# Forgetting attention and state-space steps by pairs of heads on halves of the array

### Which function is being tuned?

```python
def forgetting_attention(q, k, v, f_pre):      # 8 heads, d = 64
    F = cumsum(log_sigmoid(f_pre))
    logits = q @ k.T * d ** -0.5 + F[:, None] - F[None, :]     # causal
    return softmax(logits) @ v

def ssd(x, dt_a, bm, cm):                      # 8 heads, 64 channels, state 128
    # the chunked scan equals, for each head, over the 512 positions:
    w[t, s] = exp(cs[t] - cs[s]) * (cm[t] . bm[s])             # s <= t; cm.bm shared by 4 heads
    y[t] = sum_s w[t, s] * (x[s] * dt[s])

y = rms_norm((ssd(...) + d_skip * x) * silu(z))
```

### What was edited?

The padding goes: keys, values and the scaled state-space values are stored without zeros, and the memsets that cleared them are removed. Forgetting attention gets a loop of its own. It issues the logits of two heads together, each float32 product on 64 rows of the array (partitions 0 to 63 and 64 to 127); then the bfloat16 parts of both. Transposes come four steps after the logits, and the value products of two heads, alternating over the source tiles, each write 64 partitions of the same bank, seven and six steps after their logits. Four banks instead of three hold logits, one instead of two the outputs; eight buffers instead of four hold the probabilities, four instead of three the transposed ones. The last pair goes through its tiles from the widest to the narrowest. The state-space steps are ordered by pair, tile, head; their value products, too, are issued for two heads on two halves of the array's columns, five and four steps behind, with eight buffers instead of three for the products. The state-space stage now issues four more half-tile parts of the output projection (eight instead of four), the attention stage four more (ten instead of six); both from earlier steps on. The z pieces come in steps of 6 instead of 7.

```diff
@@ -205,15 +205,14 @@
...
-        fq, fk = arena[:, 36:40, :], arena[:, 40:48, :]
-        fv = arena[:, 48:56, :].rearrange("p (t a) n -> p t (a n)", a=2).rearrange("p t (h d) -> p t h d", h=FOX_HEADS)
+        fq, fk, fv = arena[:, 36:40, :], arena[:, 40:44, :], arena[:, 48:52, :]
...
-        xpad = arena[:, 36:44, :].rearrange("p (t a) n -> p t (a n)", a=2).rearrange("p t (h d) -> p t h d", h=SSM_HEADS)
+        xv = arena[:, 36:40, :]
...
@@ -326,31 +325,34 @@
...
-                          q=xbc[:, 6 + h // 4, j * P:], v=xpad[:, j, h, :], num=h // 2 % 2, first=j == 0 and h % 2 == 0,
+                          q=xbc[:, 6 + h // 4, j * P:], v=xv[:, j, 64 * h:64 * h + 64], num=h // 2 % 2, first=j == 0, side=slice(64 * (h % 2), 64 * (h % 2) + 64),
...
-                          last=j == TILES - 1 and h % 2 == 1, out=h // 2)
-                     for h in range(SSM_HEADS) for j in range(TILES)]
-        SSM_SLOTS = len(ssm_steps) + 2
+                          last=j == TILES - 1, out=h // 2)
+                     for c in range(SSM_HEADS // 2) for j in range(TILES) for h in (2 * c, 2 * c + 1)]
+        SSM_SLOTS = len(ssm_steps) + 5
...
-            return arena[:, 47 + n % 3, 0:SEQ - ssm_steps[n]["j"] * P]
+            return arena[:, (40, 41, 42, 43, 47, 48, 49, 54)[n % 8], 0:SEQ - ssm_steps[n]["j"] * P]
...
-        Z_STEP = 7
-        z_pieces = {Z_STEP * j + x: [(j, k) for k in ks] for j in range(4) for x, ks in enumerate(((0, 1), (2,), (3,), (4,), (5,), (6,), (7,)))}
+        Z_STEP = 6
+        z_pieces = {Z_STEP * j + x: [(j, k) for k in ks] for j in range(4) for x, ks in enumerate(((0, 1), (2,), (3,), (4, 5), (6,), (7,)))}
...
-        pair_done = {8 * c + 9: c for c in range(4)}
-        square_sum = {21: 0, 24: 1, 29: 2}
-
-        fox_steps = [dict(w=(i + 1) * P, q=fq[:, h // 2, i * P:(i + 1) * P], k=fk[:, h, 0:(i + 1) * P],
-                          more=[(spread_rows(0, h), parts(0, 1)[0:72, 0:(i + 1) * P], 0, (i + 1) * P), (idb[:], mqb[:], i * P, (i + 1) * P)],
-                          v=[fv[:, j, h, :] for j in range(i + 1)], ob=c % 2, oc=i * P, start=h % 2 == 0, stop=h % 2 == 1,
-                          claim=i == 0 and h % 2 == 0, last=i == TILES - 1 and h % 2 == 1, o=c, dst=4 + c)
-                     for c in range(4) for i in range(TILES) for h in (2 * c, 2 * c + 1)]
+        pair_done = {8 * c + 12: c for c in range(4)}
+        square_sum = {23: 0, 26: 1, 33: 2}
+
+        def fox_tiles(c):
+            return range(TILES) if c < 3 else range(TILES - 1, -1, -1)
+
+        fox_steps = [dict(w=(i + 1) * P, q=fq[64 * e:64 * e + 64, c, i * P:(i + 1) * P], k=fk[64 * e:64 * e + 64, c, 0:(i + 1) * P],
+                          more=[(spread_rows(0, 2 * c + e), parts(0, 1)[0:72, 0:(i + 1) * P], 0, (i + 1) * P), (idb[:], mqb[:], i * P, (i + 1) * P)],
+                          v=[fv[:, j, 128 * c + 64 * e:128 * c + 64 * e + 64] for j in range(i + 1)], ob=1, oc=i * P, side=slice(64 * e, 64 * e + 64),
+                          claim=i == fox_tiles(c)[0], last=i == fox_tiles(c)[-1] and e == 1, o=c, dst=4 + c)
+                     for c in range(4) for i in fox_tiles(c) for e in (0, 1)]
...
@@ -358,9 +360,10 @@
...
-        for steps, work in ((fox_steps, arena[:, 24:31, :]), (dsa_steps, arena[:, 48:55, :])):
-            for n, st in enumerate(steps):
-                st["ps"], st["ts"] = work[:, n % 4, :], work[:, 4 + n % 3, :]
+        for n, st in enumerate(fox_steps):
+            st["ps"], st["ts"], st["lb"] = arena[:, 24 + n % 8, :], arena[:, 44 + n % 4, :], (2, 3, 4, 0)[n % 4]
+        for n, st in enumerate(dsa_steps):
+            st["ps"], st["ts"], st["lb"] = arena[:, 48 + n % 4, :], arena[:, 52 + n % 3, :], 2 + n % 3
...
@@ -572,7 +575,7 @@
...
-                            b = 4 + n % 2
+                            b = 4 + n // 2 % 2
...
@@ -582,23 +585,26 @@
...
                         z_piece(j, k)
-                    if n >= 2:
-                        k, st = n - 2, ssm_steps[n - 2]
+                    if n % 2 and n >= 5:
+                        pair = [(n - 5, ssm_steps[n - 5]), (n - 4, ssm_steps[n - 4])]
+                        st = pair[0][1]
                         if st["first"]:
...
                             pe.wait_ge(vector_out, vector_at.find("xp", st["out"]))
-                        pe.wait_ge(vector_out, vector_at.find("ssd", "p", k))
-                        m = nc.tensor.matmul(bank[st["num"]][:, st["j"] * P:], st["v"], ssm_p(k), start=st["first"], stop=st["last"])
-                        m.then_inc(tensor_out, tensor_at.next("ssd", "pv", k))
+                        for k, st in pair:
+                            pe.wait_ge(vector_out, vector_at.find("ssd", "p", k))
+                        for k, st in pair:
+                            m = nc.tensor.matmul(bank[st["num"]][st["side"], st["j"] * P:], st["v"], ssm_p(k), start=st["first"], stop=st["last"])
+                        m.then_inc(tensor_out, tensor_at.next("ssd", "pv", n - 4))
+                        tensor_at.mark("ssd", "pv", n - 5)
                         if st["last"]:
...
                         add_squares(square_sum[n])
-                    if n >= SSM_SLOTS - 2:
-                        for half in (0, 1):
-                            out1_part(n - SSM_SLOTS + 2, 3, half)
+                    if 27 <= n < 35:
+                        out1_part((n - 27) // 2, 3, (n - 27) % 2)
...
@@ -679,6 +682,49 @@
...
+
+            def paired_attention(between):
+
+                N = len(fox_steps)
+                for n in range(N + 6):
+                    if 4 <= n < N + 4:
+                        k, st = n - 4, fox_steps[n - 4]
+                        b = 5 + k % 2
+                        claim(b)
+                        pe.wait_ge(vector_out, vector_at.find("fox", "p", k))
+                        for j in range(st["w"] // P):
+                            m = nc.tensor.transpose(bank[b][:, j * P:(j + 1) * P], st["ps"][:, j * P:(j + 1) * P], ident)
+                        m.then_inc(tensor_out, tensor_at.next("fox", "t", k))
+                        reader[b] = (SCALAR, ("fox", "pt", k))
+                    if n % 2 == 0 and n < N:
+                        if n % 8 == 0:
+                            pe.wait_ge(vector_out, vector_at.find("read", "fq", n // 8))
+                            pe.wait_ge(scalar_out, scalar_at.find("read", "fk", n // 8))
+                        pair = [(x, fox_steps[x]) for x in (n, n + 1)]
+                        for x, st in pair:
+                            claim(st["lb"])
+                        for x, st in pair:
+                            nc.tensor.matmul(bank[st["lb"]][:, 0:st["w"]], st["q"], st["k"], start=True, stop=False)
+                        for x, st in pair:
+                            for y, (l, r, c0, c1) in enumerate(st["more"]):
+                                m = nc.tensor.matmul(bank[st["lb"]][:, c0:c1], l, r, start=False, stop=y == len(st["more"]) - 1)
+                            m.then_inc(tensor_out, tensor_at.next("fox", "logits", x))
+                            reader[st["lb"]] = (SCALAR, ("fox", "exp", x))
+                    if n % 2 and n >= 7:
+                        pair = [(n - 7, fox_steps[n - 7]), (n - 6, fox_steps[n - 6])]
+                        if pair[0][1]["claim"]:
+                            claim(pair[0][1]["ob"])
+                        for k, st in pair:
+                            pe.wait_ge(scalar_out, scalar_at.find("fox", "pt", k))
+                        J = pair[0][1]["w"] // P
+                        for j in range(J):
+                            for k, st in pair:
+                                m = nc.tensor.matmul(bank[st["ob"]][st["side"], st["oc"]:st["oc"] + P], st["v"][j], st["ts"][:, j * P:(j + 1) * P], start=j == 0, stop=j == J - 1)
+                        m.then_inc(tensor_out, tensor_at.next("fox", "pv", n - 6))
+                        tensor_at.mark("fox", "pv", n - 7)
+                        if pair[1][1]["last"]:
+                            reader[pair[1][1]["ob"]] = (SCALAR, ("fox", "o", pair[1][1]["o"]))
+                    between(n)
...
@@ -745,7 +791,7 @@
...
-                if n >= 32:
+                if 32 <= n < 37:
...
@@ -788,7 +834,7 @@
...
-            attention("fox", fox_steps, beside_fox)
+            paired_attention(beside_fox)
...
@@ -1208,12 +1254,31 @@
...
-                    if name != "dsa" and n >= 3 and steps[n - 3]["last"]:
-                        st = steps[n - 3]
-                        act.wait_ge(tensor_out, tensor_at.find(name, "pv", n - 3))
-                        A(MIX[:, st["dst"], :], bank[st["ob"]][:], ACT.Copy).then_inc(scalar_out, scalar_at.next(name, "o", st["o"]))
...
+
+            def paired_attention(between):
+
+                N = len(fox_steps)
+                for n in range(N + 7):
+                    if n < N:
+                        st, W = fox_steps[n], fox_steps[n]["w"]
```

(65 more changed lines are left out.)

### What does the profiler show before the change?

One profiled execution on the slowest core, in us unless ns is written; L12 is line 12 of the kernel. 1 busy time (PEld: TensorE's weight loads), 2 busy tenths in 40 slices (PEclk: granted clock), 3 DMA queues, 4 the chain that ended last, 5 costly groups with the idle time before them and its releaser, 6 DMA issues.

```text
span 2235.6 us, 26904 instructions
## 1 busy us (share of the span) xinstructions
PE 2179.1 (97%) x10728; PEld 1778.9 (80%) x10736; DVE 1301.3 (58%) x1993; ACT 922.0 (41%) x1552; POOL 101.8 (5%) x125
## 2 busy tenths in 40 slices
PE   8999999999999999999999999999999999999998
PEld 7867788888888668888888887777787878888887
DVE  6355476556346757655544528756687756555534
ACT  4135553334235455333433623344445544333431
POOL 1000030000000002200000000000001310000000
PEclk9999999999999999999999999999999999999999
DMA  5212123333323203333332322202222012333332
GB/s 200 89 57 76 61 86 99 95 96 112 104 66 108 62 29 115 102 95 94 117 100 76 104 76 66 76 29 76 86 75 67 1 38 86 94 94 100 117 94 76
DMA packets 50668, 189.82 MB, mean 85 GB/s; under 512 B 5617, under 2 KB 5617, under 8 KB 49777
## 3 DMA queue, kind: packets, MB, share of 16 engines
q1 hardware_dynamic: 50544, 188.11, 26.9%
HBM read 185.99 MB, written 2.10 MB: 84 GB/s over the span
## 4 chain that ended last, share of the span: by engine, by line
PE 88%; DVE 6%; ACT 2%; issue 1%; DMA 1%; SPq 0%; POOL 0%; DVEq 0%; ACTq 0%; POOLq 0%
PE bank L383 26%; PE bank L384 25%; PE bank L385 25%; PE bank L892 2%; PE bank L675 2%; DMA ring<-stream 1%; PE bank L653 1%; PE bank L511 1%; DVE small L1729 1%; ACT whi L1066 1%; PE bank L664 1%; PE bank L866 1%; PE bank L591 1%; DVE arena L1756 1%; DVE wlo L1703 0%
## 5 line engine op out<-in xcount | busy, mean ns | idle before, releaser
L383 PE MATMUL bank<-xs,whi 128*128 128x512 f32 (+2 forms) x1992 | 772.8, 388 | 9.4 <-DVE xs L2051 7.4
L385 PE MATMUL bank<-xs,wlo 128*128 128x512 f32 (+2 forms) x1992 | 751.8, 377 | 0.0
L384 PE MATMUL bank<-xs,whi 128*128 128x512 f32 (+2 forms) x1992 | 751.7, 377 | 0.0
L1703 DVE TENSOR_TENSOR wlo<-ring,whi 128x1024 fp32r<-128x1024 f32 x333 | 416.2, 1252 | 305.3 <-ACT whi L1066 305.1
L1066 ACT ACTIVATE whi<-ring 128x1024 fp32r<-128x1024 f32 x333 | 350.3, 1053 | 270.4 <-DMA ring<-stream 268.1
L383 PEld LDWEIGHTS bank<-xs,whi 128*128 128x128 f32 x1992 | 376.8, 189 | 89.7 <-DVE wlo L1703 8.1
L385 PEld LDWEIGHTS bank<-xs,wlo 128*128 128x128 f32 x1992 | 376.5, 189 | 69.7
L384 PEld LDWEIGHTS bank<-xs,whi 128*128 128x128 f32 x1992 | 377.1, 189 | 68.0 <-issue 3.3
L383 PE MATMUL bank<-whi,xs 128*128 128x512 f32 (+1 forms) x808 | 315.6, 391 | 5.9 <-DVE wlo L1703 5.9
L384 PE MATMUL bank<-wlo,xs 128*128 128x512 f32 (+1 forms) x808 | 312.6, 387 | 0.0
L385 PE MATMUL bank<-whi,xs 128*128 128x512 f32 (+1 forms) x808 | 312.5, 387 | 0.0
(11 more groups left out here) (331 smaller groups left out, 1912.0 us busy)
## 6 DMA issues: line engine op xcount, KB each, us to landing
ring<-stream SPq DMA_DIRECT2D x333, 512.0 KB, 3.6
arena<-gains SPq DMA_DIRECT2D x5, 1024.0 KB, 5.6
arena<-xt SPq DMA_DIRECT2D x4, 512.0 KB, 6.7
arena<-xn SPq DMA_DIRECT2D x1, 2048.0 KB, 7.7
out<-arena SPq DMA_DIRECT2D x4, 512.0 KB, 2.6
con<-consts SPq DMA_DIRECT2D x1, 744.0 KB, 11.5
arena<-brow SPq DMA_DIRECT2D x1, 512.0 KB, 12.1
par<-params SPq DMA_DIRECT2D x1, 407.5 KB, 8.5
```

What stands on the lines that cost most here:

```text
L383: nc.tensor.matmul(out, ah, bh, start=first, stop=False)
L384: nc.tensor.matmul(out, ah, bl, start=False, stop=False)
L385: return nc.tensor.matmul(out, al, bh, start=False, stop=last)
L1703: V.tensor_tensor(wlo[:, v % SLOTS, :], ring[:, v % SLOTS, :], whi[:, v % SLOTS, :], ALU.subtract).then_inc(wlo_done, 1)
```

### How fast was the old version?

| | before |
|---|---|
| median of three runs | 2238.71 us |
| profiled execution, its own time | 2237.39 us |
| span in the profile | 2235.6 us |
| TensorE busy | 2179.1 us (97%) |
| TensorE weight loads busy | 1778.9 us (80%) |
| VectorE busy | 1301.3 us (58%) |
| ScalarE busy | 922.0 us (41%) |
| granted TensorE clock, mean | 0.993 |
| TensorE's share of the chain that ended last | 88% |

### What did the forecast say?

TensorE was taken to set the pace in both changed stages. Product savings (5.6, 5.7, 9.1 us) and 5 us of waits make 25 us, less 7 us for division changes: net 18, 2238.7 to 2221 us, range 2206 to 2236.

### What happened to the run time?

New time over old: 0.9983, so close to no change.

The changed kernel takes 2233.19 us (median of 20 runs, 2230.49 to 2235.58), the kernel before in the same comparison 2238.36 us (2231.51 to 2240.62). The ratio is 0.9983, 95% interval 0.9977 to 0.9989: faster by 1.7 thousandths, 3.8 us, where 18 were forecast. The medians lie 5.2 us apart, the means 3.9 us, since the runs of the kernel before spread over 9 us.

A forecast was written before the change was run, and what follows sets the result against it.

The forecast's parts named there:

- The paired products: Attention and state-space stages: two heads on array halves save 5.6 us (query-key), 9.1 us (attention values), 5.7 us (state-space values).
- 96 changes of the array's division: Four per attention pair, two per state-space pair: estimated to cost 0.08 us each, 7 us, against the savings.
- three matmul times instead of four, the second head starts with the first head's second matmul: Paired float32 products: matmuls start in program order; a lone pair takes three times, J pairs 2J+1 instead of 4J.
- The longer lag should remove most of the waits, 5 us.: Both changed stages: TensorE's waits for VectorE and ScalarE, 1.8, 3.0 and 2.0 us, mostly go, say 5 us saved.
- The tail stays about as it is.: Between 815 and 822 us, 4.58 us of work at granted clock 0.62: expected to stay about the same.
- The clock: The tail between 815 and 822 us, at a granted clock of 0.62, was expected to stay about as is.
- The other side: Halves don't overlap, 96 changes each expose a 0.19 us weight load: 18 us more, 5 us saved, 2252 us; slower: 0.09.

### Why the time fell by 4 us and not by 18

**Main cause.** TensorE's own work became shorter, by 9 us where 13 were forecast, and new waits took most of that back. Over the whole program TensorE's times from start to start, idle left out, add up to 2171.3 us before and 2162.4 us after: 8.9 us less, although the changed kernel's profiled run spent 10 us more at 1.2 GHz (45 against 35 us). Its idle time rose from 49.7 to 55.9 us, where 5 us less were forecast; the span fell by 2.5 us. That the halves of the array are what shortened the work is shown by putting the two heads' products back on the full array and changing nothing else (the heads are then mixed in their sums): the kernel took 6.5 us more (ratio to the kernel before 1.0012 instead of 0.9983). The attention part alone brings the whole gain (ratio 0.9978). In the state-space stage the halves are worth 5.5 us, and the change's own order gave all of it back: from the stage's first step to the scaling of its output it is 74.3 us before, 80.8 us with the new order without halves, 75.2 us with both, and 71.0 us with the halves and the old order. That last kernel, with value products three and two steps behind, the old z pieces and four late parts of the output projection, took 2226.07 us (ratio 0.9957), 4.7 us less than without halves in that stage and 5.8 us less than the whole change.

**The paired products, forecast 20 us less (5.6, 9.1 and 5.7), with 7 us set against them for 96 changes of the array's division (at 0.08 us each it is 7.7 us).** By start-to-start times without idle the logits' float32 products went from 17.2 to 11.9 us, the attention's value products from 16.7 to 12.2 us, the state-space value products from 17.2 to 12.0 us: 15.0 us less. The instruction ahead of a pair, which these sums leave out, took 0.093 us longer at 45 of the 48 pairs, 4.2 us, so that about 11 us remain, against 13 us net of forecast. The cost of a change was sized nearly right: 0.093 us on the way in and 0.092 us on the way out, as the pair's last matmul shows. The saving was about right because two errors offset each other. The rule "three matmul times instead of four, the second head starts with the first head's second matmul" does not hold: a pair of 512 columns took 1.72 us on the full array and 1.06 us on halves of the rows, a pair of 128 columns 0.44 and 0.42 us. That is half of the full time and 0.20 us on top for logits, 0.15 us for value products, whatever the width: the halves run side by side, and each excursion costs a fixed bit, 0.24 to 0.29 us with the instruction ahead. The Trainium skill, "TensorEngine Tiling (Array Packing)", section "Key Properties", says that tiles work independently and that a change of the tiling mode drains the engine. The trace agrees with the first (1.06 against 1.72 us); the fixed bits at both ends are in keeping with the second, though no run separates a drain from the fill of the pair. And the 22.8 us of the attention's value products were busy time, which holds the ends of matmuls that overlap other lines; start to start they had 17.2 us, 0.5 of it idle, so that there was less to halve.

**"The longer lag should remove most of the waits, 5 us."** This is the step that failed. The waits that it named did go: at transposes and for transposed copies from 4.6 to 0.5 us in the attention stage, at the state-space value products from 2.0 to 0 us. But nothing was set against it for waits that the new order brings, and they are larger: TensorE's idle time went from 6.2 to 7.4 us in the attention stage, and from 7.5 to 12.7 us between the first state-space step and the next block's first products. In the attention stage 4.3 us are waits of the value products for ScalarE's copy out of the single bank of outputs, of which the kernel before had two; no run has two banks beside the halves. The long lag itself is needed there: with the short one beside the halves the kernel took 11 us more. In the state-space stage it had little to remove (with the old lag beside the halves the value products waited 0.9 us), and what came with it did harm: z pieces that end four steps earlier, operand and weight splits put between ScalarE's exponentials, and eight parts of the output projection instead of two ahead of the last value products. One wait at the first of these parts is 4.86 us long, at 800 us; it is 4.7 us with the products on the full array, so it comes with the order.

**"The tail stays about as it is."** It did not. From the stage's first step the last value products end after 64.1 us before, 67.0 us after, and 61.0 us with the old order around the halves; TensorE starts the last sum of squares after 71.9, 72.8 and 68.6 us, and scaling follows about 2.4 us later in all three. Behind that sum comes a chain of root, scaling, splits and residuals, mostly on VectorE, that no speed of TensorE shortens. TensorE waited 5.1 us for it at the next block, 2.3 us before: in every kernel measured here with eight parts ahead of the last sum this wait is 5.1 us, and in every one with four it is 2.3 us. The four parts moved ahead, 12 matmuls of 0.23 us or 2.8 us, are missing as fill there. Moving the eight parts behind the last value products did not mend the tail: TensorE then waited 6.8 us for ScalarE's exponentials (2.2 us before that edit), ran at a clock of 0.50 between 805 and 815 us, and reached the last sum of squares 9.5 us after the square was there, because the parts stood ahead of it; the kernel took 2236.09 us.

**The clock.** The forecast kept its cost as it was. In the profiled runs the mean granted clock fell from 0.993 to 0.990, which is 5 to 7 us of full clock more lost, and less in time wherever TensorE waits anyway; over all timed runs the medians are 0.993 and 0.992, about 2 us. The stretch at 1.2 GHz near the end of the state-space stage was there before: over 20 us around it the mean clock is 0.83 in both kernels. A new one is in the attention stage (0.75 between 245 and 250 us, behind a wait of 1.6 us). The profiled run also has a longer stretch at 1.2 GHz near 1710 us, in code that did not change, and the other variants have a shorter one there, so not all can be laid to the change. In the profiled run of the kernel with the short state-space lag the mean was 0.993.

**The other side,** halves that do not overlap and 0.19 us exposed at each change of division, 2252 us: no run shows either.

What stays open: how the cost of the state-space stage's order divides between the lag of three slots and the parts moved ahead. The old z pace and splits with the long lag and eight parts kept took 2230.45 us, a step of 0.5 thousandths from the changed kernel that its interval does not separate. The traces give one share: 18 dense matmuls more (six parts) stand ahead of the last value products than with the old order, by an estimate from their 0.23 us each about 4 of the 6 us by which those products end later. Open, too, is what a second bank of outputs would save of the 4.3 us in the attention stage.

### What carries over to other kernels?

Two heads of 64 on two halves of the array save nearly half of the product's time less a fixed bit a pair, 0.15 to 0.20 us in the pair and 0.09 us on the instruction ahead. So they pay at a few hundred columns and not at 128, where a pair of logits took 0.42 us and 0.09 us ahead instead of 0.44 us. Count the work to be saved by the times from start to start, not by busy time, and look at the neighbours of the changed instructions too. A lag between stages of a pipeline is worth what its waits show: where value products waited 0.9 us with the shorter lag, a longer one had little to remove, while the attention stage, with reduction, exponential, division, transpose and copy in each step, lost 11 us without it. When a change takes away waits, look for the ones that its order and its fewer buffers bring: one bank of outputs instead of two cost three waits here, and every part moved ahead of a stage's last products delays the chain that starts from them and is missing as fill behind them.

### What was not expected of the hardware?

- Row halves and column halves of the array, with float32 operands, ran fully side by side: 12 matmuls of 128 columns on column halves took 0.81 us start to start, where the same twelve on the full array took 1.26 us; 4 matmuls of 512 columns took 1.01 us on column halves and 1.72 us on the full array.
- Entering a pair on halves added 0.093 us to the instruction ahead (a transpose 0.202 us to the next start instead of 0.109 us, a dense matmul 0.327 us instead of 0.235 us), and the pair's last matmul took 0.092 us longer than on the full array, on row halves at 128 as at 512 columns.
- The float32 weight load of 64 columns took 0.136 us (median), that of 128 columns 0.188 us: less, but not half.
- A wait of TensorE of 1.6 us at 246 us was followed by a stretch at 0.75 of the full clock over 5 us; before, this stage ran at 1.00 throughout. The sixteen value matmuls behind that wait took 1.9 us from start to next start, against 1.02 us at full clock.
